# Q projected ahead of the first norm's factor, and a last down-projection chunk added bank by bank

### Which function is being tuned?

```python
def rmsnorm(x, g):
    x32 = x.astype(jnp.float32)
    y = x32 * lax.rsqrt(jnp.mean(x32 * x32, axis=-1, keepdims=True) + EPS)
    return (y * g.astype(jnp.float32)).astype(x.dtype)
...
    proj = jnp.einsum('bsd,dc->bsc', h, w_in)
    q, k, v, o, ig, fg, cb, cc, cx, ga, gb = jnp.split(proj, _split_points(), axis=-1)
...
    i_pre = (ig + b_if[:N_HEADS_A]).astype(jnp.float32)
    logf = jax.nn.log_sigmoid((fg + b_if[N_HEADS_A:]).astype(jnp.float32))
...
    xp = xp + peer(rmsnorm(xp, norm_ffn[l]), *peer_w)
y_prompt = rmsnorm(xp, norm_final)
```

### What does the change do?

Q is projected from x times the norm's weight (XG, in high and low parts, in buffers of its own), and the first norm's factor rs is multiplied in when VectorE evicts Q. The sum of squares runs on TensorE between Q's first and second tile. VectorE and ScalarE make the normed x, which everything after Q uses, between Q's evictions. The gate projection follows Q's last tile; its row chain runs beside K, whose evictions go to ScalarE. The first weight tile is loaded between the halves of x, and the small inputs after the first four tiles. At the end the last chunk signals each bank, VectorE adds bank by bank, the eight transposes of the gathered rows run on TensorE halfway through the last chunk into banks 4 and 5, and the squares and their sum go in the order of the banks.

```diff
-        wg_hi = put("wg_hi", [P, KT, P], F32R, R[3])
-        wg_lo = put("wg_lo", [P, KT, P], F32R, R[3] + 4096)
+        wg_hi = put("wg_hi", [P, KT, P], F32R, R[4])
+        wg_lo = put("wg_lo", [P, KT, P], F32R, R[4] + 4096)
+        XG_hi, XG_lo = act_buf("xg_hi", 5, F32R), act_buf("xg_lo", 6, F32R)
+        sq_mix = act_buf("sq_mix", 1)
...
-            for k in range(KT):
+            sp.dma_start(vec[:, :, :], vecs).then_inc(vec_in, 16)
+
+            def load_x(k):
                 sp.dma_start(flat(X)[:, k, :], x[:, k, :]).then_inc(x_in[k], 16)
-            for dst, src in ((vec[:, :, :], vecs), (bias_if[:, :], bif), (m0_sb[:, :], m0),
-                             (conv0_sb[:, :, :, :], conv0), (n0_sb[:, :, :], n0T)):
-                sp.dma_start(dst, src).then_inc(consts_in, 16)
-            sp.dma_start(wg_raw[:, :, :], wgate).then_inc(wg_in, 16)
 
             def load_tile(group, r):
                 sp.dma_start(w_raw[r][:, :, :], wtiles[group * RING + r]).then_inc(raw_in[r], 16)
...
                         sp.wait_ge(lo_made, i * RING + (r - RING + 1))
                         load_tile(i, r)
 
-            for r in range(RING):
+            for k in range(KT // 2):
+                load_x(k)
+            load_tile(0, 0)
+            for k in range(KT // 2, KT):
+                load_x(k)
+            for r in range(1, RING):
                 load_tile(0, r)
+            for dst, src in ((bias_if[:, :], bif), (m0_sb[:, :], m0),
+                             (conv0_sb[:, :, :, :], conv0), (n0_sb[:, :, :], n0T)):
+                sp.dma_start(dst, src).then_inc(consts_in, 16)
+            sp.dma_start(wg_raw[:, :, :], wgate).then_inc(wg_in, 16)
             load_tiles(1, (T_GB + RING) // RING)
...
-            def sum_squares(base, out, part):
-                for k in range(KT):
-                    pe.wait_ge(sq_made, base + k + 1)
+            def sum_squares(base, out, part, order=range(KT)):
+                for n, k in enumerate(order):
+                    pe.wait_ge(sq_made, base + n + 1)
                     for a in range(2):
                         mm = nc.tensor.matmul(out[:, 512 * a:512 * a + HALF], ones[:, :], part(k)[:, a, :],
-                                              start=(k == 0), stop=(k == KT - 1))
+                                              start=(n == 0), stop=(n == KT - 1))
                     mm.then_inc(sq_used, 1)
 
+            project(0, T_Q, XG_hi, XG_lo, before=lambda k: pe.wait_ge(xl_made, k + 1))
             pe.wait_ge(masks_made, 2)
-            sum_squares(0, pair[0], lambda k: sq[k % 2])
-
+            sum_squares(0, pair[2], lambda k: sq_mix[:, k, :, :])
+            for t in range(T_Q + 1, T_Q + KT):
+                project(0, t, XG_hi, XG_lo)
             pe.wait_ge(wg_lo_made, 1)
             for k in range(KT):
                 pe.wait_ge(hl_made, k + 1)
                 for w, xs in ((wg_hi, (H_hi, H_lo)), (wg_lo, (H_hi,))):
                     for x_part in xs:
                         for a in range(2):
-                            mm = nc.tensor.matmul(pair[1][:, 512 * a:512 * a + HALF], w[:, k, :], x_part[:, k, a, :],
+                            mm = nc.tensor.matmul(pair[3][:, 512 * a:512 * a + HALF], w[:, k, :], x_part[:, k, a, :],
                                                   start=(k == 0 and w is wg_hi and x_part is H_hi),
                                                   stop=(k == KT - 1 and w is wg_lo))
             mm.then_inc(gate_done, 1)
-            project_all(T_Q, KT, H_hi, H_lo)
             project_all(T_K, KT, H_hi, H_lo)
 
             pe.wait_ge(rows_made, 1)
...
                 r, s = (T_VV + c) % RING, c % 4
                 wait_lo(pe, T_VV + c)
                 pe.wait_ge(p_lo_made, c + 1)
-                for d in BANKS_FREED:
+                for n, d in enumerate(BANKS_FREED):
                     if c == 0 and d in (0, 2):
                         pe.wait_ge(out_used, T_VV + 1 + d // 2)
                     for w, x_part in ((w_hi, P_hi), (w_hi, P_lo), (w_lo, P_hi)):
                         mm = nc.tensor.matmul(bank(d)[:, 0:ND], w[r][:, d, :], x_part[s][:, :],
                                               start=(c == 0 and w is w_hi and x_part is P_hi),
                                               stop=(c == CHUNKS - 1 and w is w_lo))
-                mm.then_inc(down_done, 1)
-            pe.wait_ge(y_used, 2)
-            pe.wait_ge(rows_used, 2 * SLOTS)
-            for k in range(KT):
-                mm = nc.tensor.transpose(bank(k // 4)[:, (k % 4) * NG:(k % 4 + 1) * NG], y_tok[0:NG, k * P:(k + 1) * P],
-                                         ident[0:NG, 0:NG])
-                if k % 4 == 3:
-                    mm.then_inc(yt_done, 1)
-            pe.wait_ge(y_used, KT)
-            sum_squares(2 * KT, pair[3], lambda k: sq_final[:, k, :, :])
+                    if c == CHUNKS - 1 or n == KT - 1:
+                        mm.then_inc(down_done, 1)
+                    if c == CHUNKS - 1 and n == KT // 2 - 1:
+                        pe.wait_ge(y_used, 2)
+                        pe.wait_ge(rows_used, 2 * SLOTS)
+                        for j, k in enumerate((4, 5, 6, 7, 0, 1, 2, 3)):
+                            mm = nc.tensor.transpose(bank(4 + j // 4)[:, (j % 4) * NG:(j % 4 + 1) * NG],
+                                                     y_tok[0:NG, k * P:(k + 1) * P], ident[0:NG, 0:NG])
+                            if j % 4 == 3:
+                                mm.then_inc(yt_done, 1)
+            pe.wait_ge(y_used, KT // 2)
+            sum_squares(2 * KT, pair[3], lambda k: sq_final[:, k, :, :], BANKS_FREED)
...
-            squares(X, 0, lambda k: (x_in[k], 16))
-            std(0, 0)
-            act.wait_ge(wg_in, 16)
-            nc.scalar.activation(wg_hi[:, :, :], wg_raw[:, :, :], ACT.Copy).then_inc(wg_hi_made, 1)
-            high_parts(0)
-            for t in range(AHEAD):
-                weights_hi(0, t)
-
-            act.wait_ge(gate_neg, 1)
-            nc.scalar.activation(grow[3][32:32 + H, :], grow[4][32:32 + H, :], ACT.Exp).then_inc(gate_act, 1)
-            act.wait_ge(gate_act, 1)
-            nc.scalar.activation(grow[5][32:32 + H, :], grow[3][32:32 + H, :], ACT.Ln, bias=1.0).then_inc(gate_act, 1)
-
-            act.wait_ge(row_args, 3)
-            nc.scalar.activation(E_row[:, :], grow[8][0:H, :], ACT.Exp, scale=-1.0).then_inc(gate_act, 1)
-            nc.scalar.activation(grow[1][0:H, :], grow[7][0:H, :], ACT.Exp).then_inc(gate_act, 1)
-            nc.scalar.activation(al_row[:, :], grow[9][0:H, 0:NSAM], ACT.Exp).then_inc(gate_act, 1)
-
-            for t in range(AHEAD, AHEAD + RING):
-                weights_hi(0, t)
-            with act.Fori(1, 3 * KT // RING) as i:
+            act.wait_ge(vec_in, 16)
+            for k in range(KT):
+                act.wait_ge(x_in[k], 16)
+                nc.scalar.activation(XG_hi[:, k, :, :], X[:, k, :, :], ACT.Copy,
+                                     scale=vec[:, G_MIX, k:k + 1]).then_inc(xh_made, 1)
+                if k == KT // 2:
+                    weights_hi(0, 0)
+            squares(X, range(KT // 2), lambda k: (x_in[k], 16), sq_mix)
+            weights_hi(0, 1)
+            squares(X, range(KT // 2, KT), lambda k: (x_in[k], 16), sq_mix)
+            weights_hi(0, 2)
+            std(0, 2)
+            for t in range(T_Q, T_K):
+                weights_hi(0, t + AHEAD)
+                high_parts(0, range(3 * (t - 1), min(KT, 3 * t)) if t else ())
+                if t == 4:
+                    act.wait_ge(wg_in, 16)
+                    nc.scalar.activation(wg_hi[:, :, :], wg_raw[:, :, :], ACT.Copy).then_inc(wg_hi_made, 1)
+            for t in range(T_K, T_V):
+                weights_hi(0, t + AHEAD)
+                if t == T_K:
+                    act.wait_ge(gate_neg, 1)
+                    nc.scalar.activation(grow[3][32:32 + H, :], grow[4][32:32 + H, :], ACT.Exp).then_inc(gate_act, 1)
+                    act.wait_ge(gate_act, 1)
+                    nc.scalar.activation(grow[5][32:32 + H, :], grow[3][32:32 + H, :], ACT.Ln, bias=1.0).then_inc(gate_act, 1)
+                wait_tile(0, t)
+                nc.scalar.activation(K[:, t - T_K, :, :], pv[t % 2], ACT.Copy, scale=float(DH) ** -0.5).then_inc(out_used, 1)
+                if t == T_K + 3:
+                    act.wait_ge(row_args, 3)
+                    nc.scalar.activation(E_row[:, :], grow[8][0:H, :], ACT.Exp, scale=-1.0).then_inc(gate_act, 1)
+                    nc.scalar.activation(grow[1][0:H, :], grow[7][0:H, :], ACT.Exp).then_inc(gate_act, 1)
+                    nc.scalar.activation(al_row[:, :], grow[9][0:H, 0:NSAM], ACT.Exp).then_inc(gate_act, 1)
+            with act.Fori(T_V // RING, 3 * KT // RING) as i:
                 for r in range(RING):
                     weights_hi(i, AHEAD + r)
 
...
                     nc.scalar.activation(w_hi[t % RING][:, :, :], w_raw[t % RING][:, :, :], ACT.Copy).then_inc(hi_made, 1)
```

(100 more changed lines are left out.)

### Where does the old version spend its time?

One profiled execution on the slowest core, in us unless ns is written; L12 is line 12 of the kernel. 1 busy time (PEld: TensorE's weight loads), 2 busy tenths in 40 slices (PEclk: granted clock), 3 DMA queues, 4 the chain that ended last, 5 costly groups with the idle time before them and its releaser, 6 DMA issues.

```text
span 2210.8 us, 35694 instructions
## 1 busy us (share of the span) xinstructions
PE 2149.6 (97%) x13536; PEld 2089.8 (95%) x13536; DVE 1390.0 (63%) x2465; ACT 864.1 (39%) x1419; POOL 736.3 (33%) x436
## 2 busy tenths in 40 slices
PE   6999989999999989999999999999999999999996
PEld 5997689999999979999999999999999999999996
DVE  5113743344313158899998888886776777766775
ACT  4112322222223233344357776775333333333332
POOL 2431012233433423367754434443511111121110
PEclk9999979999999999999999999999999999999999
DMA  3220025532223211266779999998998888888981
GB/s 124 102 84 10 15 88 188 181 111 93 86 86 126 106 58 67 88 199 200 236 238 361 346 356 341 354 351 317 393 354 301 298 304 302 304 300 293 318 286 66
DMA packets 170989, 466.09 MB, mean 211 GB/s; under 512 B 16872, under 2 KB 78184, under 8 KB 168936
## 3 DMA queue, kind: packets, MB, share of 16 engines
q1 hardware_dynamic: 113112, 274.48, 35.4%
q0 software_dynamic: 36864, 134.23, 17.4%
q10 hardware_dynamic: 20880, 55.58, 6.8%
HBM read 397.93 MB, written 66.30 MB: 210 GB/s over the span
## 4 chain that ended last, share of the span: by engine, by line
PE 84%; DVE 12%; DMA 1%; ACT 1%; issue 1%; POOL 0%; SPq 0%; DVEq 0%; ACTq 0%; POOLq 0%
PE pair L544 30%; PE pair L835 26%; PE pair L814 15%; PE pair L793 4%; DVE pr L1549 2%; PE pair L716 1%; PE pair L565 1%; DVE eq L1547 1%; DVE e L1551 1%; DVE pos L1522 1%; PE pair L624 1%; PE pair L762 1%; PE pair L643 1%; DVE erow L1575 1%; DVE best L1519 1%
## 5 line engine op out<-in xcount | busy, mean ns | idle before, releaser
L503 POOL TENSOR_TENSOR w_lo<-w_raw,w_hi 128x1024 fp32r<-128x1024 f32 x160 | 396.8, 2485 | 687.4 <-ACT w_hi L866 687.2
L1582 DVE TENSOR_TENSOR w_lo<-w_raw,w_hi 128x1024 fp32r<-128x1024 f32 x208 | 254.9, 1226 | 222.0 <-ACT w_hi L1139 150.5
L814 PE MATMUL pair<-h_hi,w_hi 128*128 128x416 f32 x1024 | 369.0, 360 | 0.1
L835 PE MATMUL pair<-p_hi,w_hi 128*128 128x416 f32 x1024 | 359.1, 351 | 3.0 <-DVE p_lo L1624 3.0
L814 PE MATMUL pair<-h_hi,w_lo 128*128 128x416 f32 x1024 | 361.1, 353 | 0.0
L835 PE MATMUL pair<-p_lo,w_hi 128*128 128x416 f32 x1024 | 359.7, 351 | 0.0
L814 PE MATMUL pair<-h_lo,w_hi 128*128 128x416 f32 x1024 | 358.4, 350 | 0.0
L835 PE MATMUL pair<-p_hi,w_lo 128*128 128x416 f32 x1024 | 357.6, 349 | 0.0
L866 ACT ACTIVATE w_hi<-w_raw 128x1024 fp32r<-128x1024 f32 x243 | 256.4, 1057 | 229.6 <-PE pair L544 175.0
L544 PE MATMUL pair<-h_hi,w_hi 128*128 128x272 f32 x1536 | 322.9, 292 | 12.8 <-DVE h_lo L1167 7.8
L515 POOL DMA_INDIRECT erow<-in_vrows,row_idx x128 | 146.7, 1146 | 510.2 <-DVE y_tok L1609 496.6
(11 more groups left out here) (283 smaller groups left out, 3058.2 us busy)
## 6 DMA issues: line engine op xcount, KB each, us to landing
w_raw<-in_wtiles SPq DMA_DIRECT2D x368, 512.0 KB
pg<-g_scratch SPq DMA_DIRECT2D x17, 1664.0 KB
a_scratch<-a_ring ACTq DMA_DIRECT2D x128, 208.0 KB
g_scratch<-g_st ACTq DMA_DIRECT2D x13, 2048.0 KB, 7.6
pa<-a_scratch SPq DMA_DIRECT2D x128, 208.0 KB, 3.0
c_ring<-in_c0T SPq DMA_DIRECT2D x32, 256.0 KB, 2.7
o_cs<-cn_ring SPq DMA_DIRECT2D x32, 256.0 KB, 2.1
x_in<-in_x SPq DMA_DIRECT2D x8, 272.0 KB, 4.7
```

What stands on the lines that cost most here:

```text
L503: nc.gpsimd.tensor_tensor(w_lo[r % RING][:, :, :], w_raw[r % RING][:, :, :], w_hi[r % RING][:, :, :].bitcast(F32), ALU.subtract).then_inc( ...
L814: mm = nc.tensor.matmul(out[:, 0:ND], w[r][:, k, :], flat(x_part)[:, k, 0:ND], start=(k == 0 and w is w_hi and x_part is H_hi), stop=(k == ...
L835: mm = nc.tensor.matmul(bank(d)[:, 0:ND], w[r][:, d, :], x_part[s][:, :], start=(c == 0 and w is w_hi and x_part is P_hi), stop=(c == CHUN ...
L1582: nc.vector.tensor_tensor(w_lo[r][:, :, :], w_raw[r][:, :, :], w_hi[r][:, :, :].bitcast(F32), ALU.subtract).then_inc(lo2_made, 1)
```

### What were the times without the change?

| what | value |
|---|---|
| time, median of 3 runs | 2215.37 us |
| profiled execution, own time | 2212.55 us |
| profiled execution, span | 2210.8 us |
| PE busy | 2149.6 us (97% of the span) |
| VectorE, ScalarE, GpSimd busy | 63%, 39%, 33% |
| DMA in the first 20 us | 249 GB/s, 0.72 of the engines' time |
| granted TensorE clock, 20 to 40 us | 0.78 |
| granted TensorE clock, 2190 to 2200 us | 0.85 |
| w_hi on ScalarE, mean of one | 1057 ns |
| w_lo on GpSimd, mean of one | 2485 ns |

### Did it help?

New time over old: 0.9933, so faster.

The changed kernel took 2201.37 us, the median of 7 runs (2195.82 to 2208.76), beside 2215.63 us for the kernel before: a ratio of 0.9933 with a 95% interval from 0.9916 to 0.995. Five more runs of it, beside nine fresh ones of the kernel before (2217.13 us), gave 2203.08 us, a ratio of 0.9937 (0.9923 to 0.9951). So the change takes about 14 us off. Single executions of one kernel scatter by 5 to 14 us. The profiled execution after spans 2194.1 us, 16.7 us less than that of before; it was the fastest of the seven, and that of before (2212.55 us) was faster than any of its seven.

A forecast was written before the change was run, and what follows sets the result against it. TensorE, busy for 97% of the span, bounds the kernel, so only its two ends can gain: about 12.5 us at the start, about 4 plus 1 or 2 at the end, together about 17.5 off 2215.4, giving 2198 us (2192 to 2205).

The forecast's parts named there:

- The start, forecast 12.5 us: From kernel start to K's last tile: its end moves from about 135.8 to 123 us, gaining about 12.5 us.
- the price of Q's first tile: At the start: every Q and K tile, the first included, takes 6.04 us, from 468 matmuls in 58.88 us.
- this loss, 2 or 3 us: At the start: a low clock could take 2 or 3 us of the 12.5 us gain back.
- its own 9 to 11: At the start: x and the first weight tile (2.8 MB) are in at about 9 to 11 us, by 249 GB/s.
- The row of 7.96 us that gave the 8: At the start: the sum of squares, now in TensorE's stream, takes 8 us, read from the profile before.
- The end, forecast 4 us and 1 or 2 for the clock: Behind the last chunk: adds run beneath it, gaining about 4 us, and 1 or 2 more if the clock stays up.
- the eight transposes cost 0.87 us, not 1.5: At the end: eight transposes join TensorE's path, at some 1.5 us by estimate.
- The block between: Everything between the two ends should shift as a block, as TensorE is busy for 97% of the span.
- The feared holes: Slower case: Q's evictions wait, TensorE pauses 1.5 us or more at 16 tiles, costing 24 us, about 2222 us; slower: 0.02.

### Why was the prediction right about the gain, and where its terms were off?

The forecast was 17.5 us less and 2198 us; measured were about 14 us less and 2201.4 us, inside the forecast range of 2192 to 2205 us. The main cause is the one it named: TensorE, busy for 97% of the span, stood still or waited at both ends, and the change puts useful work there. In the profiled executions K's last tile ends 9.5 us earlier (135.6 to 126.1 us), and the stretch behind the last chunk shrinks by 6.6 us (27.4 to 20.8 us). With the new end alone the kernel took 2209.69 us and with the new start alone 2205.01 us, beside 2218.33 us; these timed gains, 8.6 and 13.3 us between medians, add up to 21.9 us, more than the whole. With each run's missing share of the granted clock taken off its time they are an estimate of 5.4 and 5.5 us beside 10 to 12 us for the whole, and do add up; so most of the excess is what the clock happened to do, and the split into ends is read from the traces. In the traces the forecast's two misses, 3 us too much at the start and about 1 us too little at the end, run against each other, so its total (17.5 beside 16.7 us) is closer than its parts by luck.

**The start, forecast 12.5 us, profiled 9.5 us.** It said that Q begins at 12.5 us and K ends at 123 us. The step that failed is the price of Q's first tile: it was taken as 6.04 us, the price in an unbroken stream, but the tile took 8.87 us (7.9 to 8.9 us in the four traces that start this way), 2.8 us more. TensorE had done nothing until 13.69 us; the matmuls of 272 columns came every 0.226 us until 19.2 us and every 0.125 us after, the full rate. With 30 matmuls of ones put into that idle stretch, and the loads as busy as before, the tile took 6.29 us and K ended at 123.39 us. The forecast had named this loss, 2 or 3 us, but not put it in its sum. The Trainium skill, TensorE: Matmul & The Clock Gate, section What's actually happening, says that the default state is the throttled one and that activity lifts it; this trace agrees, with 0.226 us at first. Two smaller terms. Q began 1.2 us later than forecast: the forecast had the data in at 9 us, the low end of its own 9 to 11, but ScalarE takes the first weight tile behind the fifth block of x, which it could begin only at 9.5 us, so the tile's high part began at 10.16 us.

```profile
9.50 0.75 ACT L912 ACTIVATE xg_hi<-x_in,vec 128x544 fp32r<-128x544 f32 x1 [1.28 <-DMA x_in<-in_x]
10.16 1.04 ACT L878 ACTIVATE w_hi<-w_raw 128x1024 fp32r<-128x1024 f32 x1
```

And the sum of squares took 7.33 us, not 8. The row of 7.96 us that gave the 8 holds 24 of its 32 instructions; the whole took 9.94 us before. It too began at half rate there, 6 instructions in 2 us, and went on at 10 in 2 us (windows: stretch, then busy us and number of instructions of PE, PEld, DVE, ACT, POOL, then granted clock, DMA share, GB/s):

```profile
6.00:8.00 2.00, 2.00 (x6) 1.51 (x5) 0.00 (x0) 0.66 (x1) 0.00 (x0) 1.00 1.03 389
10.00:12.00 2.00, 2.00 (x10) 1.37 (x9) 0.00 (x0) 1.32 (x3) 0.00 (x0) 1.00 0.97 334
```

Now it stands behind Q's first tile and runs at the full rate throughout, 32 instructions in 7.33 us. 12.5 - 2.8 - 1.2 + 0.7 gives 9.2 us, against 9.5 in the traces.

**What the forecast didn't see at the start works for the change.** Before, Q's third tile waited 3.6 us for its eviction. In two other traces with that start the granted clock was 0.50 at 52 to 56 us, right behind the pause, and K ended at 138.3 and 138.4 us: against them the new start gains 12 to 13 us. With K's evictions put back on VectorE in the changed kernel a pause of 2.8 us came back, followed by a fall of the clock to 0.50, together 4.5 us; that kernel took 2207.59 us.

**The end, forecast 4 us and 1 or 2 for the clock, profiled 6.6 us.** Right in mechanism and close in size. The adds went beneath the last chunk, so that the 5.5 us between the last chunk and the sum of squares went; the eight transposes cost 0.87 us, not 1.5; and the sum took 7.35 us instead of 9.28. That the last is the clock was tested: with fifteen matmuls whose product is not used put into the kernel before, in the wait ahead of the sum, it took 7.35 us too. The first two windows are of the kernel before, with the clock at 0.60 and 0.83, the third of the changed kernel:

```profile
2189.00:2192.00 3.00, 3.00 (x8) 2.31 (x9) 0.00 (x0) 3.00 (x7) 0.00 (x0) 0.60 0.02 5
2192.00:2195.00 3.00, 3.00 (x12) 2.38 (x11) 0.00 (x0) 1.91 (x3) 0.00 (x0) 0.83 0.00 0
2174.00:2181.50 7.50, 7.50 (x33) 5.90 (x32) 0.85 (x2) 4.07 (x7) 0.00 (x0) 1.00 0.00 0
```

**The block between.** The forecast said that everything between shifts as a block. In the two profiled executions it does, within 0.6 us. Over eight traces, among them variants that hold only part of the change, the stretch from K's end to the last chunk's end took 2046.7 to 2048.9 us with the old start and 2047.2 to 2057.5 us with the new one. Most of the difference is time at the lower clock, 37.5 to 44.4 us of it in the old ones and 41.0 to 54.6 in the new; less half of that time the stretch is 2025.6 to 2027.9 and 2025.7 to 2030.1 us, an estimate. So no cost of the change is left there but 1 us or so. That the change makes the clock fall more often would account for the step from the 16 us that the ends give to the 14 us that were timed; it is not shown, and no run here tells it from chance.

**The feared holes.** That Q's evictions would wait for the splits and weight copies put between them didn't come: Q's tiles 2 to 8 took 42.09 us, 6.01 us each, without a pause.

### What carries over to other kernels?

A factor that each token carries can be applied after a matmul, so that the reductions that make it run beneath the first tiles instead of in front of them; put the work that the reduction needs behind the first tile, and let another engine do the evictions while one is in a long chain of small operations. Price a pause of TensorE of a few us at more than its length: here one of 2.8 to 3.6 us was followed by half the clock in three of four traces, at 1.8 to 2.5 us each. And the first matmuls after an idle start cost 1.8 times their price in the stream (0.226 against 0.125 us), which useful or even useless work ahead of them avoids. Where two kernels differ by less than 1%, compare the granted clock of their runs too.

### What did the runs show of the hardware?

The granted clock of the profile doesn't show the slow start. Windows of the changed kernel give 1.00 both while the matmuls came at half rate and after:

```profile
13.70:19.20 5.50, 5.50 (x24) 5.50 (x25) 1.91 (x3) 5.50 (x9) 2.38 (x1) 1.00 0.64 238
19.20:22.40 3.20, 3.20 (x27) 3.20 (x26) 0.00 (x0) 1.47 (x2) 2.38 (x1) 1.00 0.48 164
```

24 matmuls in 5.5 us against 27 in 3.2 us: read the rate of the matmuls themselves at a kernel's start. A low rate does show as a granted clock of 0.50 later on, as in the kernel before between 23 and 28 us (19 matmuls in 5 us).

```profile
23.00:28.00 5.00, 4.60 (x19) 4.53 (x20) 4.86 (x8) 2.17 (x4) 0.00 (x0) 0.50 0.00 0
```

The time of an execution goes with its mean granted clock: of fourteen runs of the kernel before on one chip those at 0.981 took 2222.8 and 2223.4 us, the one at 0.986 took 2212.5 us. Less (1 - clock) x span, the fourteen lie within 5.7 us instead of 10.9. One profiled execution of each kernel is one draw of this, and here that of before was a short one.
